# Reordered token-tile boundaries: transposes between the last products, and another engine for one weight remainder

## The edit

At all four boundaries the flips of tiles 0 and 1 move from behind the last product to between the products: after the first of the two last units' products of tiles 2 and 3. (After the mixture of experts only flip 0 moves, ahead of the products of tile 3.) ScalarE's and VectorE's orders change from a staggered one to nearly one tile at a time: VectorE makes tile t's residual, the low part of tile t-1, then tile t's normed tile; the next phase's first weight remainder moves from the middle to behind the last normed tile. In the feed-forward phases the low part of the last unit moves from GpSimd to VectorE.

```diff
@@ -1440,9 +1440,10 @@
                 pe.wait_ge(s.y_ready, SLOTS)
                 for t in range(2):
                     back_tokens(t, range(SLOTS - 1, SLOTS)).then_inc(s.y_tile, 1)
-                for t in range(2, TT):
-                    back_tokens(t, range(SLOTS)).then_inc(s.y_tile, 1)
-                tail_pe(nc, pe, m, s)
+                back_tokens(2, range(SLOTS)).then_inc(s.y_tile, 1)
+                tail_flips(nc, pe, m, s)(0)
+                back_tokens(3, range(SLOTS)).then_inc(s.y_tile, 1)
+                tail_pe(nc, pe, m, s, first=1)
                 return
             for c in range(4):
                 back(c, c, range(SLOTS - 1))
@@ -2311,11 +2312,10 @@
                 for t in range(TT):
                     if u == MIX_OUT and t == 2:
                         pe.wait_ge(s.merged, 6)
-                    mm = token_units(pe, ring, u, 1, t, m.Gs, m.psum, MIX_OUT)
+                    mm = token_units(pe, ring, u, t, m.Gs, m.psum, MIX_OUT)
                 mm.then_inc(ring.used, 1)
             pe.wait_ge(s.g_ready, KC)
-            for t in range(TT):
-                token_units(pe, ring, MIX_OUT + 2, 2, t, m.Gs, m.psum, MIX_OUT).then_inc(s.y_tile, 1)
+            last_token_units(pe, ring, MIX_OUT + 2, m.Gs, m.psum, MIX_OUT, s, flip=tail_flips(nc, pe, m, s))
             pe.wait_ge(s.y_tile, TT)
             pe.sem_inc(ring.used, 1)
             tail_pe(nc, pe, m, s)
@@ -2537,18 +2537,39 @@
     return m.psum[:, 2 * t:2 * t + 2, :].rearrange("p b n -> p (b n)")
 
 
-def token_units(pe, ring, u, n, t, x, psum, first):
-
-    for v in range(u, u + n):
-        w = [part.rearrange("p (k m) -> p k m", k=2) for part in ring.parts(pe, v)]
-        for half in range(2):
-            for k in range(2):
-                c = 2 * (v - first) + k
-                mm = split_matmul(ring.nc, psum[:, 2 * t + half, :], [part[:, c, t * P:(t + 1) * P] for part in x],
-                                  [part[:, k, half * S:(half + 1) * S] for part in w], c == 0, c == x[0].shape[1] - 1)
-        if n == 2 and v == u and t == TT - 1:
+def token_units(pe, ring, u, t, x, psum, first):
+
+    w = [part.rearrange("p (k m) -> p k m", k=2) for part in ring.parts(pe, u)]
+    for half in range(2):
+        mm = token_half(ring, w, 2 * (u - first), t, half, x, psum)
+    return mm
+
+
+def token_half(ring, w, c0, t, half, x, psum):
+
+    for k in range(2):
+        c = c0 + k
+        mm = split_matmul(ring.nc, psum[:, 2 * t + half, :], [part[:, c, t * P:(t + 1) * P] for part in x],
+                          [part[:, k, half * S:(half + 1) * S] for part in w], c == 0, c == x[0].shape[1] - 1)
+    return mm
+
+
+LAST_HALVES = [(v, t, half) for t in range(TT) for v in range(2) for half in range(2)]
+
+
+def last_token_units(pe, ring, u, x, psum, first, s, flip=None):
+
+    w = {}
+    for v, t, half in LAST_HALVES:
+        if v not in w:
+            w[v] = [part.rearrange("p (k m) -> p k m", k=2) for part in ring.parts(pe, u + v)]
+        mm = token_half(ring, w[v], 2 * (u + v - first), t, half, x, psum)
+        if (v, t, half) == (0, TT - 1, 1):
             mm.then_inc(ring.used, 1)
-    return mm
+        if (v, half) == (1, 1):
+            mm.then_inc(s.y_tile, 1)
+        if flip is not None and t >= 2 and (v, half) == (0, 1):
+            flip(t - 2)
 
 
 def load_rows(sp, s, rows, sources):
@@ -2584,24 +2605,34 @@
 
 def tail_act(nc, act, m, s, post=True, pre=True, ring=None, u=0):
 
-    for step in range(TT + 2):
-        if post and step < TT:
-            tail_y_root(nc, act, m, s, step)
-        if ring is not None and step == TT - 1:
+    for t in range(TT):
+        if post:
+            tail_y_root(nc, act, m, s, t)
+        if ring is not None and t == TT - 1:
             ring.make_high(act, u)
-        if pre and 1 <= step <= TT:
-            tail_x_root(nc, act, m, s, step - 1)
-        if pre and step >= 2:
-            tail_high(nc, act, m, s, step - 2)
-
-
-def tail_pe(nc, pe, m, s):
-
-    for t in range(TT):
+        if pre:
+            if t:
+                tail_high(nc, act, m, s, t - 1)
+            tail_x_root(nc, act, m, s, t)
+    if pre:
+        tail_high(nc, act, m, s, TT - 1)
+
+
+def tail_flips(nc, pe, m, s):
+
+    def flip(t):
         pe.wait_ge(s.h_tok, t + 1)
         for c in range(KC):
             mm = nc.tensor.transpose(token_psum(m, t)[:, c * P:(c + 1) * P], m.hT[:, t, c * P:(c + 1) * P], m.const("ident"))
         mm.then_inc(s.h_flip, 1)
+    return flip
+
+
+def tail_pe(nc, pe, m, s, first=2):
+
+    flip = tail_flips(nc, pe, m, s)
+    for t in range(first, TT):
+        flip(t)
 
 
 def tail_dve(nc, dve, m, s, link, row, pre=None, gated=False, keep=True, ring=None):
@@ -2634,15 +2665,16 @@
         at = slice(t * P, (t + 1) * P)
         low_part(nc, m.Hl[:, :, at], by_feature(token_psum(m, t)), m.Hh[:, :, at]).then_inc(s.t_ready, 1)
 
-    for step in range(TT + 2):
-        if step < TT:
-            residual(step)
-        if ring is not None and step == TT - 1:
-            ring.make_low_beside(dve)
-        if pre is not None and 1 <= step <= TT:
-            normed(step - 1)
-        if pre is not None and step >= 2:
-            low(step - 2)
+    for t in range(TT):
+        residual(t)
+        if pre is not None:
+            if t:
+                low(t - 1)
+            normed(t)
+    if ring is not None:
+        ring.make_low_beside(dve)
+    if pre is not None:
+        low(TT - 1)
 
 
 def phase_ffn(nc, m, ph, ring, d, layer, following):
@@ -2680,7 +2712,7 @@
 
         @block.gpsimd
         def _(pool):
-            ring.make_lows(pool, n, False)
+            ring.make_lows(pool, n - 1, False)
 
         @block.tensor
         def _(pe):
@@ -2690,11 +2722,10 @@
                 for t in (2, 3, 0, 1):
                     if u == up:
                         pe.wait_ge(s.read_out, up - 3 + (t + 2) % 4)
-                    mm = token_units(pe, ring, u, 1, t, m.ffs, m.psum, up)
+                    mm = token_units(pe, ring, u, t, m.ffs, m.psum, up)
                 mm.then_inc(ring.used, 1)
             pe.wait_ge(s.f_low, 2 + up)
-            for t in range(TT):
-                token_units(pe, ring, n - 2, 2, t, m.ffs, m.psum, up).then_inc(s.y_tile, 1)
+            last_token_units(pe, ring, n - 2, m.ffs, m.psum, up, s, flip=None if last_layer else tail_flips(nc, pe, m, s))
             pe.wait_ge(s.y_tile, TT)
             pe.sem_inc(ring.used, 1)
             if not last_layer:
@@ -2747,6 +2778,11 @@
                 low_part(nc, tile_of(m.ffs[1], u, turn), t[:, 1, :], tile_of(m.ffs[0], u, turn)).then_inc(s.f_low, 1)
             over_units(dve, up, body)
             link = Link(dve, s.v, up)
+            g = ring.first + n
+            dve.wait_ge(ring.low_done, g - 1)
+            if following is not None:
+                dve.wait_ge(ring.loaded[g % 2], 16 * (g // 2 + 1))
+            ring.make_low_beside(dve)
             dve.wait_ge(s.rows_here, 16 if last_layer else 32)
             tail_dve(nc, dve, m, s, link, norm_rows[:, 0, :], None if last_layer else norm_rows[:, 1, :], keep=not last_layer,
                      ring=None if last_layer else ring)
```

## The computation

```python
for l in range(DEPTH):                                   # DEPTH = 2
    h = rmsnorm(x, norm_mix_pre[l])
    proj = h @ w_in[l]
    ...
    merged = gates[:, :, 0] * y_ret + gates[:, :, 1] * y_sc + gates[:, :, 2] * y_cf
    x = x + rmsnorm(merged @ w_o[l], norm_mix_post[l])
    h = rmsnorm(x, norm_ffn_pre[l])
    up = causal_dwconv(h @ w_up[l], ffn_conv_w[l])
    gate, val = jnp.split(up, 2, axis=-1)
    f = (jax.nn.silu(gate) * val) @ w_down[l]
    x = x + rmsnorm(f, norm_ffn_post[l])
```

## The kernel as it stood

| What | Value |
|---|---|
| median of three runs | 3214.59 us |
| profiled execution, its own time | 3218.19 us |
| its span in the trace | 3216.4 us |
| TensorE busy (share of span) | 2983.1 us (93%) |
| VectorE, ScalarE, GpSimd busy | 2010.5, 1270.8, 356.6 us |
| low part of a 128x2048 unit: GpSimd, VectorE, mean | 4615 ns, 2293 ns |
| high part of a unit on ScalarE, mean | 1914 ns |
| one tile chain, from the timelines | squares 1.03 to 1.06 us, roots 0.29 us, scaling 1.28 us, sum 1.23 us, normed tile 1.28 us, high 1.02 us, low 1.23 us |
| transposes: idle of TensorE before the flips | 69.6 us, 16 flips, all four boundaries |
| first tile's square to the end of the last tile's low: mixer 0, feed-forward 0 | 1940.16 to 1973.3 us, 2325.32 to 2358.88 us |
| second mixture of experts: first residual to last low's end | 1462.83 to 1492.3 us |

### One profiled run, no edit

One profiled execution on the slowest core, in us unless ns is written; L12 is line 12 of the kernel. 1 busy time (PEld: TensorE's weight loads), 2 busy tenths in 40 slices (PEclk: granted clock), 3 DMA queues, 4 the chain that ended last, 5 costly groups with the idle time before them and its releaser, 6 DMA issues. The chain is left out here.

```text
span 3216.4 us, 32992 instructions
## 1 busy us (share of the span) xinstructions
PE 2983.1 (93%) x12720; PEld 2342.1 (73%) x12720; DVE 2010.5 (63%) x2440; ACT 1270.8 (40%) x1522; POOL 356.6 (11%) x113
## 2 busy tenths in 40 slices
PE   5897888979899879998999998999989999989998
PEld 5435666758788657777877786888777777778886
DVE  7686699958688359993656644664046665455621
ACT  4442477734311148772222234443132223244422
POOL 0201000000000100000000001444300000024442
PEclk8898899989899989999999998999989999989999
DMA  6144399833200119982222222223222222313222
GB/s 243 59 151 183 123 412 406 320 115 115 69 20 7 32 70 355 352 323 99 92 78 79 92 90 81 92 91 105 105 91 86 79 79 83 114 66 105 91 101 77
DMA packets 91728, 428.39 MB, mean 133 GB/s; under 512 B 10118, under 2 KB 14503, under 8 KB 65224
## 3 DMA queue, kind: packets, MB, share of 16 engines
q1 hardware_dynamic: 88136, 401.36, 34.7%
q10 hardware_dynamic: 3456, 25.17, 2.0%
HBM read 424.39 MB, written 2.10 MB: 133 GB/s over the span
## 5 line engine op out<-in xcount | busy, mean ns | idle before, releaser
L220 PE MATMUL psum<-h_high,weights_low 128*128 128x512 f32 x1856 | 735.7, 396 | 21.3 <-DVE h_low L339 8.7
L221 PE MATMUL psum<-h_high,weights_high 128*128 128x512 f32 x1856 | 729.6, 393 | 0.0
L222 PE MATMUL psum<-h_low,weights_high 128*128 128x512 f32 x1856 | 729.4, 393 | 0.0
L179 ACT ACTIVATE weights_high<-weights_raw 128x2048 fp32r<-128x2048 f32 x166 | 317.8, 1914 | 802.9 <-PE psum L222 769.3
L183 POOL TENSOR_TENSOR weights_low<-weights_raw,weights_high 128x2048 fp32r<-128x2048 f32 x72 | 332.2, 4615 | 2267.8 <-ACT weights_high L179 2267.8
L220 PEld LDWEIGHTS psum<-h_high,weights_low 128*128 128x128 f32 x1856 | 353.0, 190 | 108.3 <-issue 33.1
L339 DVE TENSOR_TENSOR weights_low<-weights_raw,weights_high 128x2048 fp32r<-128x2048 f32 x94 | 215.5, 2293 | 315.7 <-ACT weights_high L179 315.7
L221 PEld LDWEIGHTS psum<-h_high,weights_high 128*128 128x128 f32 x1856 | 353.2, 190 | 75.1 <-issue 1.4
L222 PEld LDWEIGHTS psum<-h_low,weights_high 128*128 128x128 f32 x1856 | 352.4, 190 | 75.1
L1579 DVE TENSOR_TENSOR weights_low<-more_raw,weights_high 128x1024 fp32r<-128x1024 f32 x168 | 203.5, 1225 | 16.8 <-ACT weights_high L1198 10.1
L2739 DVE SCALAR_TENSOR_TENSOR ff_tiles<-psum,params,ff_tiles 128x510 f32<-128x510 f32 (+1 forms) x176 | 123.8, 745 | 135.2 <-ACT ff_tiles L2717 129.3
(11 more groups left out here) (449 smaller groups left out, 4741.6 us busy)
## 6 DMA issues: line engine op xcount, KB each, us to landing
weights_raw<-in_moe SPq DMA_DIRECT2D x168, 512.0 KB, 5.6
more_raw<-in_moe SPq DMA_DIRECT2D x168, 512.0 KB, 5.6
weights_raw<-in_w_mix SPq DMA_DIRECT2D x76, 1024.0 KB, 4.8
weights_raw<-in_w_ffn SPq DMA_DIRECT2D x66, 1024.0 KB, 4.8
mod_weights<-in_ada_w ACTq DMA_DIRECT2D x24, 1024.0 KB, 8.0
mod_weights<-in_ada_w SPq DMA_DIRECT2D x32, 512.0 KB, 3.7
weights_raw<-in_hy_w_in SPq DMA_DIRECT2D x12, 1024.0 KB, 4.8
mod_weights<-in_ada_w SPq DMA_DIRECT2D x8, 1024.0 KB, 22.8
```

The lines of the kernel that those rows point to most:

```text
L179: self.nc.scalar.activation(self.high[:, g % 2, :], self.raw[:, g % 2, :], ACT.Copy).then_inc(self.high_done, 1)
L220: nc.tensor.matmul(out, w[1], rhs[0], start=start, stop=False)
L221: nc.tensor.matmul(out, w[0], rhs[0], start=False, stop=False)
L222: return nc.tensor.matmul(out, w[0], rhs[1], start=False, stop=stop)
```

## Measured

The edit hardly moved the run time (-0.22%).

The kernel with the change takes 3205.97 us (median of 14 runs, 3202.86 to 3208.94), the kernel before 3213.17 us in 14 runs beside it (3210.43 to 3217.39). The ratio is 0.9978 with a 95% interval of 0.997 to 0.9985, so by this ratio the change saves 7.1 us of 3213.17, and the interval reaches from 4.8 to 9.6 us. The share of the span in which TensorE is busy is 93% as before; the span of the profiled execution is 3201.0 us.

What follows compares the result with a forecast made beforehand. The prediction took TensorE to bound the kernel except at the phase ends, where it waits. Its terms 5.2 + 4 + 1.4 made about 10.6 us, giving 3204 us, range 3196 to 3211 us.

Steps and rivals of the forecast that it cites:

- The mixer as the model: Feed-forward phases' last unit: low part on VectorE as in mixers, 7.36 instead of 12.08 us, worth about 4.7 us at two places.
- The end of the program: After feed-forward 1's last unit: all later work is chained to its products, gain 5.2 us, 2.2 low part plus 3 slow matmuls.
- Feed-forward 0: At its end and boundary: gain reaches the boundary only in part, as VectorE waits for the norm rows; 4 us.
- The moved flips: At the boundaries: each of two mixer boundaries 32.4 instead of 33.1 us, 0.7 us gained; nothing after the mixture of experts.
- strongest way to the other side: Waits at flip 0 halve TensorE's speed, some 3 us at four boundaries, ending at 3222 us; chance of slower 0.04.
- What ends a boundary in the new order: At boundaries: two flips of about 1.2 us each push tile 3's products back; its square to low part takes 11 to 12 us.

## Afterwards

### Why the prediction was right in its cause and too large in its size

The forecast was 3204 us, 10.6 us less than before; the kernel took 3205.97 us, 7.1 us less, with an interval of 4.8 to 9.6 us. The main cause is the low part of the feed-forward phases' last weight unit, what is left of the unit when its rounded high part is subtracted. GpSimd needed 4.50 us for it, VectorE 2.29 us, and TensorE's wait for it shrank from 3.93 us to 1.77 and 1.75 us in the two phases, with no matmul spaced 0.43 us behind it where there had been 14. With this part alone the kernel took 3203.31 us against 3212.73 us, ratio 0.997 (0.9957 to 0.9982). The Trainium skill ("GPSIMD Engine Reference", section 3.1) states that an add of two inputs of 2048 float32 elements takes 4497 ns on GpSimd and 2293 ns on VectorE; the traces agree with 4.50 and 2.29 us for this unit, while the 72 units that GpSimd made in the kernel before took 4.62 us on average.

- The mixer as the model. The forecast read the price off a phase that already made this low part on VectorE: 7.36 us there from the last high part to the first complete tile, against 12.08 us. After the change it is 7.44 and 7.45 us. This step held to a tenth of a microsecond.
- The end of the program, 5.2 us, of which 3 us were slow matmuls. Measured: 4.63 + 0.46 = 5.09 us. That it is TensorE's wait and not GpSimd's slowness as such was shown by keeping GpSimd and giving TensorE 5.4 us of products ahead of the low part: the kernel took 3203.22 us against 3212.73 us, and no matmul was slow.
- Feed-forward 0, 4 us instead of 4.7, because VectorE would have to wait for the norm rows (normalization weights that a DMA brings). Measured: 4.64 - 0.95 = 3.69 us, which is near 4 us in part by luck. With the low part alone the rows landed 5.46 us after the first square, later than the 4.24 us assumed from the mixer, and the full 5.05 us were gained: in the old order the rows cost nothing. In the whole change they landed after 5.31 us and held back the moved transposes. Its boundary was 2.64 us longer than mixer 0's, 1.05 us of them by the longer wait (3.01 instead of 1.96 us) and 1.6 us, an estimate from eight matmuls at 0.43 instead of 0.23 us, by slow matmuls that the 4 us did not contain. Loading the rows sooner was not tried.
- The moved flips (the transposes of a finished tile, put between the last products), 0.7 us for each mixer and nothing after the mixture of experts. This is the step that failed: it took TensorE to go on at full speed behind its wait at flip 0. The wait of nearly 2 us was foreseen rightly (1.96 and 1.88 us). Mixer 0 did go on at full speed, and its boundary, from the first tile's square to the next phase, became 1.25 us shorter. In mixer 1 six matmuls behind the wait were slow, the granted clock of the stretch was 0.86, and the boundary became 0.33 us longer; in feed-forward 0 eight were slow and it became 0.95 us longer. The two mixers together gave 0.92 us instead of 1.4, and over all four boundaries nothing was left (0.10 us longer). The forecast had slow matmuls at these waits only as its strongest way to the other side, at some 3 us for each of four boundaries; they came at two, and the same mixer boundary with and without them differs by 1.6 to 1.7 us.
- What ends a boundary in the new order. The forecast had tile 3's products pushed back by the flips, and 11 to 12 us from tile 3's square to its low part. That held: in mixer 0 it took 11.58 us, after mixer 0, feed-forward 0 and mixer 1 11.93 to 11.95 us passed from that square to the next phase's first high part, and the square itself waited for the last product. So each wait and each slow matmul ahead of that product lengthens the boundary. With flip 0 moved to where its tile is ready and flip 1 behind the last product, no slow matmul was left ahead of the last product and mixer 1's boundary fell from 33.82 to 32.71 us, but mixer 0's rose from 32.23 to 32.99 us, since flip 1 now came 0.83 us later.
- The two parts do not add. With the flips and orders alone the kernel took 3208.52 us, ratio 0.9987 (0.9978 to 0.9996); feed-forward 0's boundary was 3.0 us shorter, for its first tile came late, the norm rows landed 2.93 us after it, and flip 0 waited only 0.27 us. The faster low part brings the products forward by more than the norm rows, and the flip no longer fits.

By the forecast's own terms the traces give 5.09 + 3.69 + 0.92 = 9.70 us instead of 10.6. By all stretches of the two traces the change is worth 9.6 us, by the times 7.1 us. The first lies at the edge of the interval of the times; the difference of 2.5 us, the larger part of what the forecast was too high by, is not explained. Whether the reordered boundaries on top of the low part cost 1.3 us (by the stretches, against the low part alone) or nothing stays open.

### What to carry to other kernels

Look for the same step made by two engines in two phases: the phase that has the faster one gives the price of the change without a model. Before moving a slow step to another engine, see whether other products can be put in front of its consumer; here that took 3203.22 us, against 3203.31 us with the faster engine. A step that is put between products must have its input ready at that point, counted from the new times of everything ahead of it: at the same boundary the moved transposes went with 3.0 us less behind a wait of 0.27 us and with 0.95 us more behind a wait of 3.01 us.

### What the runs showed of the hardware

Whether TensorE falls to the lower of its two levels after a wait of about 2 us with transposes behind it is not decided by the length of the wait alone. In the whole change the products after a wait of 1.96 us (mixer 0) ran at 0.23 us apart and those after 1.88 us (mixer 1) at 0.43 us; with the flips and orders alone it was the other way round, slow after 2.04 us in mixer 0 and fast after 1.93 us in mixer 1. At the ends of the mixer and feed-forward phases of all six kernels, 18 gaps of about 2.1 us between two matmul starts, ahead of the last unit's products and with no transposes in them, were never followed by slow matmuls; the four of 4.3 us always were, by 14, 14, 14 and 7 of them. The lower level is 1.2 GHz and the higher 2.4 GHz: the spacing of the 512-column matmuls goes from 0.43 to 0.23 us. The Trainium skill ("TensorE: Matmul & The Clock Gate", part 1) states that the number of slow matmuls at a kernel's start varies between runs of one kernel. The 14 and 7 slow matmuls behind equal gaps of 4.3 us in one execution (with the flips and orders alone) are a variation of the same kind, in the middle of a kernel. The eight transposes of a tile took 1.09 us after an idle time of 1.26 us and 1.97 us after 4.00 us.
